# Feed-forward part in pairs of column blocks, with seven products of tile sums in 33 of 128 groups

**Profiler page.** One profiled execution on the slowest core, in us unless ns is written; L12 is line 12 of the kernel. 1 busy time (PEld: TensorE's weight loads), 2 busy tenths in 40 slices (PEclk: granted clock), 3 DMA queues, 4 the chain that ended last, 5 costly groups with the idle time before them and its releaser, 6 DMA issues.

```text
span 1996.6 us, 25655 instructions
## 1 busy us (share of the span) xinstructions
PE 1991.1 (100%) x9106; PEld 1647.8 (83%) x9106; DVE 1302.9 (65%) x1511; ACT 1128.0 (56%) x1301; POOL 198.7 (10%) x191
## 2 busy tenths in 40 slices
PE   9999999999999999999999999999999999999999
PEld 8888888888887888888888888888888888888887
DVE  5777777777888777776675665656555555654554
ACT  6666666667776555556764444555445435534542
POOL 2110120112231211110000000010000000000000
PEclk9999999999999999999999999999999999999999
DMA  7787887889997666666996667767667666766775
GB/s 248 205 204 203 215 201 202 222 231 237 245 231 217 193 197 194 195 190 189 233 241 204 200 208 237 219 190 232 197 189 211 223 195 190 234 199 181 218 221 162
DMA packets 332464, 419.52 MB, mean 210 GB/s; under 512 B 147264, under 2 KB 147712, under 8 KB 332112
## 3 DMA queue, kind: packets, MB, share of 16 engines
q1 hardware_dynamic: 331456, 415.23, 73.0%
q10 hardware_dynamic: 448, 2.24, 0.3%
q0 software_dynamic: 464, 0.77, 0.2%
HBM read 382.46 MB, written 2.16 MB: 193 GB/s over the span
## 4 chain that ended last, share of the span: by engine, by line
PE 98%; ACT 1%; DVE 0%; DMA 0%; issue 0%; SPq 0%; DVEq 0%; ACTq 0%
PE ps L676 32%; PE ps L677 31%; PE ps L678 31%; PE ps L855 1%; PE ps L624 1%; PE ps L842 0%; DMA f_half<-r_half 0%; PE ps L688 0%; PE ps L727 0%; PE ps L750 0%; PE ps L876 0%; ACT whi L987 0%; PE ps L724 0%; ACT r_half L1479 0%; PE ps L752 0%
## 5 line engine op out<-in xcount | busy, mean ns | idle before, releaser
L1518 DVE TENSOR_TENSOR wlo<-raw,whi 128x1024 fp32r<-128x1024 f32 x703 | 886.9, 1269 | 600.8 <-ACT whi L987 598.6
L987 ACT ACTIVATE whi<-raw 128x1024 fp32r<-128x1024 f32 x703 | 738.3, 1057 | 602.0 <-PE ps L678 578.8
L676 PE MATMUL ps<-whi,xT_hi 128*128 128x512 f32 x1268 | 498.3, 393 | 0.0
L678 PE MATMUL ps<-whi,xT_lo 128*128 128x512 f32 x1268 | 493.8, 389 | 0.0
L677 PE MATMUL ps<-wlo,xT_hi 128*128 128x512 f32 x1268 | 493.5, 389 | 0.0
L678 PEld LDWEIGHTS ps<-whi,xT_lo 128*128 128x128 f32 x1268 | 238.0, 188 | 50.2
L676 PEld LDWEIGHTS ps<-whi,xT_hi 128*128 128x128 f32 x1268 | 238.1, 188 | 49.0 <-issue 1.4
L677 PEld LDWEIGHTS ps<-wlo,xT_hi 128*128 128x128 f32 x1268 | 238.2, 188 | 47.3
L676 PE MATMUL ps<-whi,fT_hi 128*128 128x512 f32 x512 | 199.3, 389 | 0.1
L676 PE MATMUL ps<-whi,hT_hi 128*128 128x512 f32 x512 | 199.3, 389 | 0.0
L678 PE MATMUL ps<-whi,hT_lo 128*128 128x512 f32 x512 | 199.2, 389 | 0.0
(11 more groups left out here) (290 smaller groups left out, 1989.8 us busy)
## 6 DMA issues: line engine op xcount, KB each, us to landing
raw<-in_w_in SPq DMA_DIRECT2D x319, 512.0 KB, 4.3
raw<-in_w_up SPq DMA_DIRECT2D x128, 512.0 KB, 4.2
raw<-in_w_down SPq DMA_DIRECT2D x128, 512.0 KB, 4.3
raw<-in_w_ssm_out SPq DMA_DIRECT2D x64, 512.0 KB, 4.2
raw<-in_w_attn_out SPq DMA_DIRECT2D x32, 512.0 KB, 4.0
raw<-in_w_out SPq DMA_DIRECT2D x32, 512.0 KB, 4.4
arow<-arows SPq DMA_DIRECT2D x16, 512.0 KB, 4.9
x_in<-in_x SPq DMA_DIRECT2D x4, 512.0 KB, 8.0
```

The lines of the kernel that those rows point to most:

```text
L676: mm(dst, xh, whi[sl][:, kk, :], start=(s == 0 and kk == 0), stop=False)
L678: last = mm(dst, xl, whi[sl][:, kk, :], start=False, stop=(s == US - 1 and kk == UK - 1))
L987: A(whi[s % SLOTS][:, :, :], raw[s % SLOTS][:, :, :], ACT.Copy).then_inc(hi_ready, 1)
L1518: V.tensor_tensor(wlo[s % SLOTS][:, :, :], raw[s % SLOTS][:, :, :], fp(whi[s % SLOTS][:, :, :]), ALU.subtract).then_inc(lo_ready, 1)
```

**Timings so far.**

- median of 3 timed executions: 1998.27 us (1998.1 to 1998.66)
- span of the profiled execution: 1996.6 us
- TensorE matmul busy: 1991.1 us, 9106 matmuls
- VectorE busy: 1302.9 us (65%)
- ScalarE busy: 1128.0 us (56%)
- chain that ended last: PE 98%, ACT 1%
- mean granted TensorE clock: 1.000 of full speed

**Task.**

```python
h = h + (g_attn * y_attn + g_ssm * y_ssm) @ w_out        # h: 256 x 2048
u = rms_norm(h, mlp_norm_w) @ w_up                       # w_up: 2048 x 8192
h = h + jnp.square(jax.nn.relu(u)) @ w_down              # w_down: 8192 x 2048
```

**Change tried.** The feed-forward part now works in 16 pairs of column blocks (1024 columns, four pairs for each quarter: two of `w_up`, two of `w_down`). A pair has 8 groups, and a group is 256 rows by 1024 columns: 2 by 2 weight tiles times 2 by 2 activation tiles, eight tile products. In 33 of the 128 groups (three in each first up pair but the very first pair, which has none; two in every other pair) seven products take the place of the eight, three matmuls each, on sums and differences of the tiles. For those groups VectorE makes four 128x512 sums of weight tiles (`t_sum`), which are split like the weights (`t_hi_`, `t_lo_`), while one of the four plain weight tiles is no longer split; sums of activation tiles are made and split once for each row group. The results gather in all eight PSUM banks: banks 0, 1, 6 and 7 hold the four output tiles, banks 2 to 5 four further sums, which VectorE adds to the outputs after the last group of a pair (`u_sums`, `up_sums`, `h_from_sums`). Weight buffers hold whole groups: three of raw data, two of high and low parts; preparation runs one group ahead. The square of the activation moves to ScalarE. The small parts for the first pair and the end of the kernel are reordered too, semaphores with one use are merged, and the loops over quarters are written out. The diff is cut to its core: removed lines stand only in the transposing DMA, and blank lines are left out.

```diff
+UP_SEVEN = (0, 3, 5)
+UP_SEVEN_LATE = (0, 3)
+DOWN_SEVEN = (0, 5)
+UP_ORDER = (0, 1, 2, 3, 4, 5, 6, 7)
+UP_ORDER_LATE = (0, 1, 2, 4, 3, 5, 6, 7)
+DOWN_ORDER = (0, 1, 2, 3, 4, 5, 6, 7)
+DOWN_ORDER_LATE = (0, 1, 2, 3, 5, 4, 6, 7)
+def seven(m):
+    if m == 0:
+        return ()
+    return (UP_SEVEN, UP_SEVEN_LATE, DOWN_SEVEN, DOWN_SEVEN)[m % 4]
+def quads(m):
+    order = (UP_ORDER, UP_ORDER_LATE, DOWN_ORDER, DOWN_ORDER_LATE)[m % 4]
+    if m < PAIRS - 1:
+        return [(True, s) if s in seven(m) else (False, ((s, 0), (s, 1))) for s in order]
+    head = [(True, s) if s in seven(m) else (False, ((s, 0), (s, 1))) for s in order[:6]]
+    return head + [(False, ((order[6], 0), (order[7], 0))), (False, ((order[6], 1), (order[7], 1)))]
...
+        raw4 = [sb("raw4", *(("RAW", 8192 * j) if j < 2 else ("D", 12 * KB)), [P, 4, COLS]) for j in range(3)]
+        whi4 = [sb("whi4", "HI", 8192 * j, [P, 4, COLS], f32r) for j in range(2)]
+        wlo4 = [sb("wlo4", "LO", 8192 * j, [P, 4, COLS], f32r) for j in range(2)]
...
                 sp.wait_ge(r_halved, n + 1)
-                if n:
-                    sp.wait_ge(f_joined, n)
-                sp.dma_start_transpose(f_half[:, a, :, :], r_half[:, a, :, :].rearrange("p t n -> p (t n)")) \
-                    .then_inc(r_turned, 16)
+                if n % 2:
+                    sp.wait_ge(r_turned, 32 * n)
+                    src, dst = r_half1[:, a, 0:NTOK, :], f_half1
+                else:
+                    if n:
+                        sp.wait_ge(f_joined, n - 1)
+                    src, dst = r_half0[:, a, :, :], f_half0
...
+            def mlp_loads(m):
+                for j in range(QUADS):
+                    is_seven, what = quads(m)[j]
+                    n = QUADS * m + j
+                    tiles = raw4[n % 3]
+                    if is_seven:
+                        sp.wait_ge(lo_ready, M0 + 2 * n - 4)
+                        sp.dma_start(tiles[:, 1:3, :], mlp_src(m, what, 0)).then_inc(raw_in[raw_slot(m, j, 0)], 16)
+                        sp.dma_start(tiles[:, 0:4:3, :], mlp_src(m, what, 1)).then_inc(raw_in[raw_slot(m, j, 1)], 16)
+                    else:
+                        for i, (s, a) in enumerate(what):
+                            if n < 2:
+                                sp.wait_ge(lo_ready, M0 + 2 * n + i - 3)
+                            elif n > 2:
+                                sp.wait_ge(lo_ready, M0 + 2 * n + i - 5)
+                            sp.dma_start(tiles[:, 2 * i:2 * i + 2, :], mlp_src(m, s, a)) \
+                                .then_inc(raw_in[raw_slot(m, j, i)], 16)
+                            if n == 0 and i == 1:
+                                h_turn(2, 0)
+                            if n == 1 and i == 0:
+                                h_turn(2, 1)
+                    if m and (m - 1) % 4 < 2 and j in TURN_AT:
+                        p = (m - 1) // 4 * 2 + (m - 1) % 4
+                        for a in range(2):
+                            r_turn(2 * p + TURN_AT.index(j), a)
+            TURN_AT = (4, 5)
+            for m in range(PAIRS):
+                mlp_loads(m)
+            sp.wait_ge(c_free, 2 * PAIRS - 2)
+            if DOWN_SEVEN:
+                sp.wait_ge(h_step, 2 * seven_downs_before(PAIRS - 1))
+            sp.dma_start(out[:, 0:2 * COLS].rearrange("(t p) n -> p t n", p=P), h[:, :, 0:2 * COLS]).then_inc(stored, 16)
+            sp.wait_ge(h_final, 1)
+            sp.dma_start(out[:, 2 * COLS:3 * COLS].rearrange("(t p) n -> p t n", p=P),
+                         h[:, :, 2 * COLS:3 * COLS]).then_inc(stored, 16)
+            sp.wait_ge(h_final, 2)
...
+            C_BANK = ((0, 1), (6, 7))
+            P1_BANK, P6_BANK, P5_BANK, P7_BANK = 2, 3, 4, 5
...
+                def product(bank, xh, xl, wh, wl):
+                    first = not begun[bank]
+                    begun[bank] = True
+                    left[bank] -= 1
+                    if bank in (0, 1, 6, 7) and first and m:
+                        pe.wait_ge(c_free, 2 * m - 1 if bank < 2 else 2 * m)
+                    dst = ps[bank]
+                    mm(dst, xh, wh, start=first, stop=False)
+                    mm(dst, xh, wl, start=False, stop=False)
+                    return mm(dst, xl, wh, start=False, stop=(left[bank] == 0))
+                def classical(j, what):
+                    for i, (s, a) in enumerate(what):
+                        n = M0 + 2 * (QUADS * m + j) + i
+                        sl = n % SLOTS
+                        inputs_ready(s)
+                        pe.wait_ge(hi_ready, n + 1)
+                        pe.wait_ge(lo_ready, n + 1)
+                        for t in range(NTOK):
+                            for kk in range(UK):
+                                kt = UK * s + kk
+                                last = product(C_BANK[t][a], x_hi[:, kt, t * P:(t + 1) * P], x_lo[:, kt, t * P:(t + 1) * P],
+                                               whi[sl][:, kk, :], wlo[sl][:, kk, :])
+                            if m == PAIRS - 1 and j == QUADS - 1 and i == 1 and t == 0:
+                                last.then_inc(tail_pe, 1)
+                        last.then_inc(unit_used, 1)
+                        if m == 0 and j == 0 and i == 1:
+                            h_transposes()
...
+                    def p1():
+                        product(P1_BANK, *x_tile(0, 0), *w_tile(1)).then_inc(unit_used, 1)
+                    def p2_p3():
+                        product(0, *x_tile(1, 0), *w_tile(2))
+                        product(1, *x_form(3), *w_tile(3)).then_inc(unit_used, 1)
+                    def p5_p7():
+                        pe.wait_ge(t_hi, 2 * v + 1)
+                        pe.wait_ge(t_lo, 2 * v + 1)
+                        product(P5_BANK, *x_form(0), *t_tile(0))
+                        product(P7_BANK, *x_form(2), *t_tile(1)).then_inc(t_used, 1)
+                    def p6():
+                        pe.wait_ge(t_hi, 2 * v + 2)
+                        pe.wait_ge(t_lo, 2 * v + 2)
+                        product(P6_BANK, *x_form(1), *t_tile(2))
+                    def p4():
+                        product(6, *x_tile(1, 1), *t_tile(3)).then_inc(t_used, 1)
+                    pe.wait_ge(hi_ready, n + 2)
+                    pe.wait_ge(lo_ready, n + 2)
+                    p1()
+                    if j == 0:
+                        p5_p7()
+                        p6()
+                        p2_p3()
+                    else:
+                        p2_p3()
+                        p5_p7()
+                        p6()
+                    p4()
...
+            def mlp_hi(m, j, only=None):
+                is_seven, what = quads(m)[j]
+                n = M0 + 2 * (QUADS * m + j)
+                src, dst = raw4[(QUADS * m + j) % 3], whi4[n // 2 % 2]
+                if not is_seven:
+                    for i in range(2) if only is None else only:
+                        act.wait_ge(raw_in[raw_slot(m, j, i)], raw_count(m, j, i))
+                        act.wait_ge(unit_used, n + i - SLOTS + 1)
+                        A(dst[:, 2 * i:2 * i + 2, :], src[:, 2 * i:2 * i + 2, :], ACT.Copy).then_inc(hi_ready, 1)
+                    return
+                v = sevens_before(m, j)
+                act.wait_ge(raw_in[raw_slot(m, j, 0)], raw_count(m, j, 0))
+                act.wait_ge(unit_used, n - 2)
+                A(dst[:, 1:3, :], src[:, 1:3, :], ACT.Copy).then_inc(hi_ready, 1)
+                act.wait_ge(raw_in[raw_slot(m, j, 1)], raw_count(m, j, 1))
+                A(dst[:, 3, :], src[:, 3, :], ACT.Copy).then_inc(hi_ready, 1)
+                act.wait_ge(t_made, 3 * v + 1)
+                A(t_hi_[:, 0:2, :], t_sum[:, 0:2, :], ACT.Copy).then_inc(t_hi, 1)
+                act.wait_ge(t_made, 3 * v + 3)
+                A(t_hi_[:, 2:4, :], t_sum[:, 2:4, :], ACT.Copy).then_inc(t_hi, 1)
+            def p1_copy(m):
+                act.wait_ge(t_used, 2 * sevens_before(m + 1))
+                if (m - 1) % 4 < 2:
+                    act.wait_ge(r_turned, 64 * ((m - 1) // 4 * 2 + (m - 1) % 4 + 1))
+                elif seven(m - 1):
+                    act.wait_ge(h_step, 2 * seven_downs_before(m))
+                A(ust[:, 0, :], ps[2], ACT.Copy).then_inc(p1_copied, 1)
+            def relu(m):
+                for t in range(NTOK):
+                    pair = ust[:, 2 * t:2 * t + 2, :]
+                    if seven(m):
+                        act.wait_ge(c_free, 2 * m + t + 1)
+                        A(pair, pair, ACT.Relu, scale=rstd2[:, t:t + 1]).then_inc(r_ready, 1)
                     else:
+                        act.wait_ge(unit_used, M0 + 2 * QUADS * (m + 1))
+                        if m == 0:
+                            act.wait_ge(rstd2_ready, 1)
+                        elif t == 0 and seven_downs_before(m):
+                            act.wait_ge(h_step, 2 * seven_downs_before(m))
```

(222 more changed lines are left out.)

307 lines of the change are left out of this document (167 added, 140 removed).

**Outcome.** The edit cost 1.2% of the run time.

The changed kernel takes 2021.59 us (median of 4 runs, 2021.3 to 2023.77), the kernel before 1998.18 us on the same chip (4 runs, 1997.91 to 1998.66). The ratio is 1.0119, with a 95% interval of 1.0105 to 1.0133: 23.4 us slower. That lies inside the range of the prediction and on the side that was forecast. The profiled execution of the changed kernel is the longest of its four, 2023.77 us, so what is counted in its trace adds up to a little more than 23.4 us.

What follows compares the result with a forecast made beforehand. The prediction took TensorE to bound the feed-forward part, with VectorE over 90% loaded after the change. Its terms, 1998 - 22 (matmuls) + 25 (pair ends) + 28 (activation joins), gave 2029, rounded to 2026 us, range 1983 to 2055.

Steps and rivals of the forecast that it cites:

- the two places of the waits: Feed-forward part: TensorE waits at pair ends, about 25 us, and in the eight pairs that join the activation, 28 us.
- TensorE saves 22.4 us: Feed-forward part: three matmuls left out in each of 33 groups, 99 x 0.226 = 22.4 us less.
- VectorE is over 90% loaded: Each feed-forward quarter: some 155 us of VectorE work against about 168 us of TensorE, only one group prepared ahead.
- At each pair's end 1 to 2.4 us, 15 times, 25 us: From a pair's second-to-last group: VectorE has 16.5 us of ordered work, TensorE allows 15.6; waits total about 25 us.
- Where activations are joined, 3.5 us in eight pairs, 28 us: Pairs joining the activation: VectorE waits for transposes, then copies 1.5 us before next weights; 3.5 us a pair, 28 in all.
- the sum, 2029 us: Whole kernel: 1998 - 22 + 25 + 28 = 2029 us, rounded to the forecast 2026 us.
- The other side, 1986 us: VectorE's work fits before the deadlines, some 10 us of waits left, 1986 us; faster by over 0.2% had chance 0.34.

**Why the prediction was right.**

The measured time, 2021.6 us, is 4.6 us below the forecast of 2026 us. The stated range, 1983 to 2055 us, reached to both sides of the old time, so that the time fell into it says little; what could fail was the direction (0.61 was given to slower), and the two places of the waits. The main cause of the slowdown is that VectorE, which works through its queue in order, makes the low parts of weight groups too late. Making a seven-product group costs it 6.8 us and an ordinary one 2.3 us, while TensorE takes 4.8 and 5.4 us over them. With the sums of weight tiles and their low parts cut to 16 of 512 columns, and all matmuls kept, the kernel ran at 0.9973 of the time before instead of 1.0119: 29 us of the loss went with VectorE's work on them. Of the 46 us that TensorE loses, some 36 lie behind the first pair, and in the kernel with VectorE's work cut 5 of these were left.

- *TensorE saves 22.4 us.* Right: 9106 matmuls became 9007, and each takes 0.2267 us from start to start.
- *VectorE is over 90% loaded.* Its work was sized a little high: a quarter takes 147.0 us of VectorE, not 155, in part because large instructions are cheaper than the same elements in two (2.29 us for 2048 elements against 2 x 1.22 us). Against the 168 us that 741 matmuls need, that is 88%. The average would leave room. TensorE still waited, since weights can be prepared only one group ahead and the added work comes in bunches. In that same quarter VectorE sat idle 25 us waiting for high parts of groups whose buffers were not free yet.
- *At each pair's end 1 to 2.4 us, 15 times, 25 us.* The place was right, the size too high: 7 ends cost 1.8 us, 7 cost 0.46 us, and the end of the first pair 7.7 us with its half clock. Together 23.5 us; but without the first pair, which had another cause, 15.8 us.
- *Where activations are joined, 3.5 us in eight pairs, 28 us.* Right in place, too high in size, and with one wrong reason. Measured were 15 us in the four second up pairs (4.6 of them half clock) and 5 us in the four first down pairs. I had VectorE waiting for the transposes; it did so once, for 0.7 us, in the whole feed-forward part. I had put a transpose at 6.1 us; it landed in 3.4 us (median; 6.6 at most) and, but for that once, in time. What was late was VectorE's own work in line before the next weights: with the four seven-product groups at that place turned into ordinary ones, the kernel took 9.8 us less although TensorE had 12 matmuls more.
- *What I had missed, the first pair.* ScalarE's ReLU of that pair stands ahead of its split of the next group and waits for TensorE to end, so TensorE then idles 5.8 us; with 2.0 us at its second group and the half clock that pair loses 9.7 us. With the two swapped the ratio fell from 1.0119 to 1.0092, 5.4 us, and the 5.8 us gap was gone. What makes the second group of this pair 2.0 us late was not tested.
- *What I had missed, the clock.* After four of its gaps TensorE ran at 1.2 GHz for some matmuls: 4.6 us behind three of the gaps at the joins and 1.9 us behind the first pair's end. The two overestimates, 9 and 8 us, and the first pair's 9.7 us that I had not counted leave the sum, 2029 us, 7 us too high. That the forecast is off by only 4.6 us is luck twice over: errors of opposite sign cancel, and 2029 was called "rounded" to 2026, which takes off 3 us for no reason.
- *The other side, 1986 us.* It needed only some 10 us of waits. With VectorE's sums taken away the kernel did reach 0.9973 of the time before, 1993 us on that scale; with them it could not.

The layout in pairs shows in the result only through the seven-product groups: with eight products everywhere the kernel was 2.3% slower than before, because the single set of output banks makes TensorE wait 1.4 to 2.3 us at each pair's end, and the seven-product groups that open each pair hide that wait. So the 1.2% is what the two cost together; which share belongs to the layout has no single answer.

**What to carry to other kernels.**

Trading matmuls for elementwise work pays only while every deadline of the engine that does that work is met, not while its average load is below 100%: here, at 88%, the late low parts behind the first pair cost some 36 us for the 22.4 us that the matmuls saved. Write down, for each buffer that can be prepared only one step ahead, what stands in the queue between the moment it comes free and the moment it is needed; where joins, evictions and the costly group fall in the same step, move one of them or make that group the cheap kind. And look at each instruction that waits for the end of a stage (a ReLU, an eviction) for work behind it in the same queue that the next stage needs.

**What the runs showed of the hardware that I had not expected.**

A gap of TensorE of 2.5 us was enough for the granted clock to fall to 1.2 GHz, but not each time. In the changed kernel the gaps at 1554, 1732 and 1909 us are 2.52, 2.52 and 2.53 us long and sit at the same place of their quarters; the matmuls behind the first and third start 0.43 us apart, those behind the second 0.23 us. What TensorE had done before each was the same run of groups. With the ReLU of the first pair moved, the gap of the first quarter stayed (2.80 us, 2.78 in the changed kernel), but the low clock behind it did not come. With eight products everywhere, gaps of 2.46 us were followed by a low clock four times of seven. So such a gap costs its own length, and sometimes about 1.5 us more.
